# Attention of an eight-core trunk kernel: every matmul in two halves of 64 rows, one step of scores and one of values an entry

**Profiler page.** The page is one execution under the profiler, slowest core; times in us unless marked ns, Lnnn a source line. Parts: engine busy times, 40 slices in busy tenths (PEclk is TensorE's granted clock), DMA queues, the critical chain, the costliest instruction groups (busy, mean ns, idle before and its releaser), DMA issues.

```text
span 1886.3 us, 36149 instructions; the slowest of 8 cores (1875.9 to 1886.3 us)
## 1 busy us (share of the span) xinstructions
PE 1797.9 (95%) x12721; PEld 918.6 (49%) x12721; DVE 924.6 (49%) x1388; ACT 1020.9 (54%) x1350; POOL 355.4 (19%) x570
## 2 busy tenths in 40 slices
PE   1899999998999999999999998999999999999996
PEld 0544545444555555555555554444444444444443
DVE  7246575633232323321111116567767767766766
ACT  1465565565777777777777775333433434434432
POOL 1136464550000000000000003031221221311311
PEclk9999999998999999999999999999999999999999
DMA  9943534136554334301010022031121220320211
GB/s 255 218 143 118 167 128 140 66 92 163 115 144 113 77 107 110 88 21 40 10 41 10 7 77 93 1 112 62 51 90 49 87 90 35 101 90 23 90 45 46
DMA packets 62002, 165.62 MB, mean 88 GB/s; under 512 B 8706, under 2 KB 26114, under 8 KB 61570
## 3 DMA queue, kind: packets, MB, share of 16 engines
q1 hardware_dynamic: 56546, 149.41, 24.6%
q0 software_dynamic: 5280, 13.90, 4.6%
q10 hardware_dynamic: 2, 0.01, 0.0%
HBM read 131.82 MB, written 45.36 MB: 94 GB/s over the span
## 4 chain that ended last, share of the span: by engine, by line
PE 88%; DMA 4%; DVE 3%; POOL 2%; issue 2%; ACT 1%; SPq 1%; DVEq 0%; POOLq 0%; ACTq 0%
PE ps_D L902 13%; PE ps_C L994 5%; PE ps_B L732 5%; PE ps_A L732 5%; PE ps_C L836 4%; PE ps_A L836 4%; PE ps_B L836 4%; PE ps_A L994 3%; PE ps_B L994 3%; PE ps_A L1020 3%; PE ps_B L959 3%; PE ps_D L722 3%; PE ps_C L846 3%; PE ps_A L846 3%; PE ps_B L846 2%; PE ps_B L1020 2%
## 5 line engine op out<-in xcount | busy, mean ns | idle before, releaser
L902 PE MATMUL ps_D<-sb_KR,sb_P 128*128 128x129 bf16 x4416 | 303.2, 220 | 0.3 <-ACT sb_P L1112 0.3
L902 PEld LDWEIGHTS ps_D<-sb_KR,sb_P 128*128 128x128 bf16 x4416 | 261.5, 98 | 79.9 <-issue 74.7
L1112 ACT ACTIVATE sb_P<-ps_C 128x1024 bf16<-128x1024 f32 x187 | 190.9, 1021 | 70.6 <-PE ps_C L846 66.5
L1112 ACT ACTIVATE sb_P<-ps_A 128x1024 bf16<-128x1024 f32 x185 | 188.9, 1021 | 60.7 <-PE ps_A L846 59.5
L1112 ACT ACTIVATE sb_P<-ps_B 128x1024 bf16<-128x1024 f32 x180 | 183.7, 1020 | 60.4 <-PE ps_B L846 58.3
L1828 POOL TENSOR_SCALAR sb_rt<-sb_ms 128x1 f32<-128x1 f32 x120 | 52.1, 434 | 833.9 <-ACT sb_sq L1113 757.5
L836 PE MATMUL ps_C<-sb_QA,sb_KT 128*128 128x512 bf16 x374 | 112.0, 381 | 7.5 <-DMA sb_QP<-qp_d 4.0
L836 PE MATMUL ps_A<-sb_QA,sb_KT 128*128 128x512 bf16 x370 | 110.4, 380 | 4.0 <-ACT sb_P L1112 1.8
L1546 DVE RECIPROCAL sb_rcp<-ps_D 128x4 f32<-128x4 f32 x40 | 7.3, 182 | 212.1 <-PE ps_D L902 212.1
L836 PE MATMUL ps_B<-sb_QA,sb_KT 128*128 128x512 bf16 x360 | 107.4, 380 | 1.9 <-DVE sb_R L1615 1.1
L732 PE MATMUL ps_A<-sb_hT,sb_W_in 128*128 128x512 bf16 x480 | 108.5, 379 | 0.5 <-ACT sb_W_in L1112 0.5
(11 more groups left out here) (240 smaller groups left out, 3001.0 us busy)
## 6 DMA issues: line engine op xcount, KB each, us to landing
sb_X<-xs SPq DMA_DIRECT2D x32, 512.0 KB, 8.4
sb_adar<-w_adaT SPq DMA_DIRECT2D x32, 512.0 KB, 5.2
sb_Y<-xs SPq DMA_DIRECT2D x32, 512.0 KB, 5.0
ys<-sb_Y SPq DMA_DIRECT2D x32, 512.0 KB, 3.2
sb_adas<-w_adaT SPq DMA_DIRECT2D x16, 512.0 KB, 12.0
sb_Wi<-w_inc POOLq DMA_DIRECT2D x8, 768.0 KB, 7.8
sg_d<-sb_sgA SPq DMA_DIRECT2D x10, 512.0 KB, 4.4
qa_d<-sb_qab SPq DMA_DIRECT2D x10, 512.0 KB, 2.7
```

The costliest lines, as they stand in the source:

```text
L902: ins = pe.matmul(DbO[:, c // 2, c % 2, 0:129], pb[:, half * 512 + c * 128:half * 512 + (c + 1) * 128], KR[:, 2 * d["pair"] + half, 0:129] ...
L1112: return act.activation(out=out, in_=in_, func=func, scale=scale, bias=bias)
```

**Timings so far.**

- time, median of 3 runs: 1884.75 us (1884.1 to 1886.55)
- profiled execution, span of the slowest core: 1886.3 us (the cores: 1875.9 to 1886.3)
- busy TensorE matmul / ScalarE / VectorE / GpSimd: 95% / 54% / 49% / 19%
- chain that ended last, by engine: TensorE 88%, DMA 4%, VectorE 3%
- 500 to 600 us: TensorE busy, ScalarE busy, granted clock: 99.58 us, 75.51 us, 1.00
- mean granted clock over the span, slowest core: 0.993

**Computes.**

```python
# keys: 4096 latent tokens + 256 cached ones (latent queries), 256 tokens (prompt queries)
s = (jnp.einsum('bqhd,bkhd->bhqk', q_nope, k_nope, preferred_element_type=jnp.float32)   # 128 deep
     + jnp.einsum('bqhr,bkr->bhqk', q_pe, k_pe, preferred_element_type=jnp.float32))     # 64 deep
p = jax.nn.softmax(s * sm_scale, axis=-1).astype(v.dtype)
o = jnp.einsum('bhqk,bkhd->bqhd', p, v)
mixed = o_a * jax.nn.silu(gate_a)
```

**Patch.** Scores, rotary parts, values, the turning of the output and its product with the value weights are all issued as matmuls of 64 rows, in pairs: one on rows 0 to 63, one on rows 64 to 127, each into another PSUM bank; each bank gets its other half in a second part, after a wait of TensorE for its own first part. The work goes in entries of one step of scores and one of values, two steps behind. The last steps and the last unit's value product keep 128 rows. D is begun by the start flag in place of the zero matmuls; VectorE copies it out raw in float32 and scales from the copy. There are eight buffers of probabilities in place of six. Side work is moved to other steps.

```diff
-            def values(n):
-                d = steps[n]
-                pb = P[n % 6]
+            def score_first(n):
+                g = group_of[n]
...
+                S, k0, qa, qp_ = score_halves(n)
                 for half in range(2):
-                    pe.matmul(S[:, half * 512:(half + 1) * 512], KT[:, 2 * d["pair"] + half, :], qa, start=True,
+                    r0, r1 = half * 64, half * 64 + 64
+                    pe.matmul(S[:, half * 512:(half + 1) * 512], KT[r0:r1, k0 + half, :], qa[r0:r1], start=True,
                               stop=False)
                 for half in range(2):
+                    r0, r1 = half * 64, half * 64 + 64
+                    ins = pe.matmul(S[:, half * 512:(half + 1) * 512], KP[r0:r1, k0 // 2, :], qp_[r0:r1], start=False,
+                                    stop=False)
+                ins.then_inc(s_Sh, 1)
+
+            def score_second(n):
+                S, k0, qa, _ = score_halves(n)
+                pe.wait_ge(s_Sh, n + 1)
+                for half in range(2):
+                    r0, r1, other = half * 64, half * 64 + 64, 1 - half
+                    ins = pe.matmul(S[:, other * 512:(other + 1) * 512], KT[r0:r1, k0 + other, :], qa[r0:r1],
+                                    start=False, stop=True)
                 ins.then_inc(s_S, 1)
...
+            def values_first(n):
+                d = steps[n]
+                pb = P[n % 8]
+                k0 = 2 * d["pair"]
                 if d["i"] == 0:
                     take("D0")
                     take("D1")
-                    for a in range(2):
-                        pe.matmul(DbO[:, a], zer[:, 0:128], zer[:], start=True, stop=False)
+                pe.wait_ge(s_P, n + 1)
+                for key in range(2):
+                    for c in range(2):
+                        for half in range(2):
+                            r0, r1 = half * 64, half * 64 + 64
+                            q0 = key * 512 + (2 * half + c) * 128
+                            ins = pe.matmul(DbO[:, half, c, 0:129], pb[r0:r1, q0:q0 + 128], KR[r0:r1, k0 + key, 0:129],
+                                            start=(d["i"] == 0 and key == 0 and c == 0), stop=False)
+                ins.then_inc(s_Vh, 1)
...
+            def values_second(n):
+                # the same eight matmuls with each half of the rows into the other bank, then s_V
...
+            for e, (scored, valued) in enumerate(entries):
+                for m in scored:
+                    score_first(m)
+                if valued and valued[0] >= 1:
+                    pe.wait_ge(s_V, valued[0])
+                for m in valued:
+                    values_first(m)
+                if e in value_at:
+                    value_first(value_at[e], side_group[("value", e)])
+                for m in scored:
+                    score_second(m)
+                if valued:
+                    pe.wait_ge(s_Vh, valued[-1] + 1)
+                for m in valued:
+                    values_second(m)
+                if e in value_at:
+                    value_second(value_at[e], side_group[("value", e)])
+                if e in turn_at:
+                    turn_o(turn_at[e], side_group[("turn", e)])
...
             def o_norm(d):
                 u = d["u"]
                 v.wait_ge(s_V, d["end"] + 1)
-                if u >= 2:
-                    v.wait_ge(s_oe, u - 1)
-                v.reciprocal(out=rcp[u % 2][:], in_=DbO[:, :, :, 128:129]).then_inc(s_rc, 1)
-                v.wait_ge(s_rc, u + 1)
+                if u >= 1:
+                    v.wait_ge(s_rc, 2 * u)
+                v.tensor_copy(out=oraw, in_=DbO[:, :, :, 0:129]).then_inc(s_oe, 1)
+                v.wait_ge(s_oe, u + 1)
+                v.reciprocal(out=rcp[u % 2][:], in_=oraw[:, :, :, 128:129]).then_inc(s_rc, 1)
+                v.wait_ge(s_rc, 2 * u + 1)
                 if u >= 2:
                     v.wait_ge(s_sb, u - 1)
-                v.tensor_tensor(out=on[u % 2][:].rearrange("p (a c n) -> p a c n", a=2, c=2), in0=DbO[:, :, :, 0:128],
-                                in1=rcp[u % 2][:].broadcast_to([128, 2, 2, 128]), op=ALU.mult).then_inc(s_oe, 1)
+                v.tensor_tensor(out=on[u % 2][:].rearrange("p (a c n) -> p a c n", a=2, c=2), in0=oraw[:, :, :, 0:128],
+                                in1=rcp[u % 2][:].broadcast_to([128, 2, 2, 128]), op=ALU.mult).then_inc(s_rc, 1)
```

More of the change, by code:

```diff
@@ L207, in build_program @@
         mixA = [at(p2, "mixA%d" % i, [128, 512], BF16) for i in range(4)]
+        oraw = at(p2, "oraw", [128, 2, 2, 130], F32)[:, :, :, 0:129]
+        P67 = [at(p2, "P%d" % i, [128, D], BF16) for i in range(6, 8)]
         assert p2[0] <= xreg, (p2[0], xreg)
@@ L212, in build_program @@
         SG = [at(x2, "SG0", [128, 4, 512], BF16), SG1, SG2]
-        P = [at(x2, "P%d" % i, [128, D], BF16) for i in range(6)]
+        P = [at(x2, "P%d" % i, [128, D], BF16) for i in range(6)] + P67
         wr = [w0]
@@ L407, in one_step @@
                               qs=blk % 2 if blk < NBL else 2))
[L410 removed]
         for lu in range(32):
             for i in range(17):
[L413 to L415 removed]
                 one_step(("l", lu), lu, lu % 2, lu // 4, (lu % 4,), None, i, 17)
[L417 removed]
+            if lu % 4 == 2:
                 pu = lu // 4
[L419 removed]
                 one_step(("p", pu), lu, 1 - lu % 2, NBL + pu // 4, (2 * (pu % 2), 2 * (pu % 2) + 1),
@@ L422, in build_program @@
         NS = len(steps)
-        NR = len(rounds)
         by_end = sorted(units.values(), key=lambda d: d["u"])
-        round_of = {n: r for r, members in enumerate(rounds) for n in members}
+        unit_ended = {d["end"]: d for d in by_end}
         step_of = {(d["lu"], d["i"]): n for n, d in enumerate(steps) if d["seq"] is None}
[L427 to L441, removed]
+        entries = []
@@ new lines, in build_program @@
+        pending = []
+        ended = True
+        n = 0
+        while n < NS:
+            if ended:
+                entries.append(((n, n + 1), ()))
+                pending += [n, n + 1]
+                n += 2
+                ended = False
+                continue
+            valued = []
+            while not ended and pending and pending[0] <= n - 2 and len(valued) < 2:
+                valued.append(pending.pop(0))
+                ended = valued[-1] in unit_ended
+            entries.append(((n,), tuple(valued)))
+            pending.append(n)
+            n += 1
+            ended = ended and bool(valued) and unit_ended[valued[-1]]["seq"] is None
@@ new lines, in build_program @@
+        LAST = tuple(pending)
+        NE = len(entries)
+        entry_of = {n: e for e, (scored, _) in enumerate(entries) for n in scored}
+        ends_at = {e: unit_ended[n] for e, (_, valued) in enumerate(entries) for n in valued if n in unit_ended}
+        turn_at, value_at = {}, {}
+        for d in by_end[:-1]:
+            if d["seq"] is None:
+                turn_at[entry_of[step_of[(d["lat"] + 1, 5)]]] = d
+                value_at[entry_of[step_of[(d["lat"] + 1, 8)]]] = d
+            else:
+                turn_at[entry_of[step_of[(d["lat"] + 1, 10)]]] = d
+                value_at[entry_of[step_of[(d["lat"] + 1, 12)]]] = d
@@ new lines, in build_program @@
+        ADA = [(lu, i) for lu in range(2, 21) for i in ((14,) if lu % 4 == 3 else (11, 14))][:32]
+        ada_at = {entry_of[step_of[at]]: a for a, at in enumerate(ADA)}
+        mix_at = entry_of[step_of[(1, 10)]]
+        mods_at = entry_of[step_of[(21, 11)]]
+        table_at = entry_of[step_of[(21, 14)]]
+        diag_at = {entry_of[step_of[(22 + r, 13)]]: r for r in range(8)}
+        row_at = {entry_of[step_of[(22 + r, 15)]]: r for r in range(8)}
+        load_q_at = {entry_of[step_of[(4 * b, 8)]]: b + 1 for b in range(1, NBL - 1)}
@@ L445, in build_program @@
+        load_qp_at = entry_of[step_of[(16, 4)]]
+        first_rows_at = entry_of[step_of[(30, 12)]]
         line = [0, 1, 2]
         group_of, side_group = {}, {}
[L447 to L451, removed]
+        for e, (scored, _) in enumerate(entries):
+            for m in scored:
                 group_of[m] = line.pop(0)
                 line.append(group_of[m])
-            for kind, table in (("turn", turn_at), ("value", value_at), ("row", row_at), ("table", {table_at: 0})):
-                if r in table:
+            for kind, table in (("value", value_at), ("turn", turn_at), ("row", row_at), ("table", {table_at: 0})):
+                if e in table:
@@ L600, in sync_program, with store_mix_a @@
             load_q(1, 1, 1)
-            for n in range(NR + 6):
-                if n in value_at:
[L603 to L612, removed]
+            def store_mix_a(d):
+                u = d["u"]
+                c0, c1 = unit_cols(d["seq"])
+                hh = d["heads"]
+                sp.wait_ge(s_ma, u + 1)
+                if d["seq"] is None:
```

(126 more changed lines are left out.)

94 lines of the change are left out of this document (39 added, 55 removed).

**Effect.** Slower: a run takes 0.56% more time than it did.

The changed kernel took 1895.52 us (median of 4 runs, 1895.24 to 1901.09); the kernel before, on the same chip, 1885.65 us. The ratio is 1.0056 with a 95% interval from 1.0038 to 1.0073: a little slower, by 10 us. All times from here on are of executions in which neither die stood out by a lower granted clock and a longer span. The profiled execution has a span of 1899.1 us on the slowest core, and its cores range from 1881.3 to 1899.1 us, where those of before lie within 10.4 us.

A forecast was written before the change was run, and what follows sets the result against it. TensorE was taken to bound the attention. Removing row switches and zero matmuls saves 68 us, own waits give 31 us back, with some loss at unit ends: net about 50 us off 1885, so 1836 us, between 1808 and 1882.

The forecast's parts named there:

- The sum: Whole kernel: 68 us removed, 31 us back in waits, some loss at unit ends, net about 50 us in 1885: 1836 us.
- some loss at unit ends: Ends of attention units, where the backlog is made up: some loss, given no size of its own.
- The bound: Attention: TensorE is busy nearly without a gap; a step takes 1.21 us, ScalarE needs 1.02 us of it.
- What is removed: Attention: switches of 296 rounds, about 0.2 us each (59 us), and 80 zero matmuls (9 us) go: 68 us.
- Pairs of 64-row matmuls stream as fast as one of 128 rows: Attention matmuls: streamed columns are kept, three pairs of 512 (0.65 us) and eight of 129 (0.46 us), 1.11 us a step.
- The way to a slower kernel that was named: Value pairs, four instructions for two, at 80 ns or more, not 57: costs 102 us, about 1950 us; slower had chance 0.15.
- TensorE's waits for its own first halves cost 60 ns an entry, 31 us: Two added waits in each of some 520 entries, 30 ns lost on average a wait: 31 us back.
- the cover of 0.23 us of values: One own wait an entry has 0.23 us of values ahead, where a 512-column matmul is in flight 0.38 us.
- the fetching of instructions: TensorE's instruction supply: no term in the forecast; more instructions appear only in the slower case, as slower-streaming value pairs.
- The raw copy of the output only moves VectorE's work: VectorE's raw copy of the output: claimed only to move its work, with no time added to the sum.

**Why the prediction was wrong.**

The forecast was 1836 us, 50 us faster, with four chances in five for faster; measured were 1895.5 us, 10 us slower. The main cause: the change removed about 68 us of row switches and zero matmuls, as forecast, and gave back more than that, 48 us (by count) to 59 us (by a run without them) in TensorE's waits for its own first halves and some 23 us in stops for instructions that came late, with the half clock behind some of them.

- **The sum.** It did not come out as written: 68 us removed less 31 us for the waits are 37 us, and some loss at unit ends was to come off that, yet the text went on with 50 us and 1836. Its own terms say 1848 us or a little more. That is 12 us of the miss of 60; the rest is in the terms.
- **The bound.** TensorE bounds the attention, and ScalarE's 1.02 us a step do not. Right: with the waits removed an entry fell from 1.21 to 1.10 us, so nothing else held it at 1.21.
- **What is removed: 68 us of switches between 128 and 64 rows and of zero matmuls.** Right, as far as the runs can tell. Before, the first value matmul came 0.32 us after the last rotary pair, now 0.22. With own waits gone and half as many value instructions the kernel took 1817 to 1820 us, 67 to 70 us less than the kernel before beside it. That this meets 68 so closely is in part luck: in that kernel the groups of values also streamed in 222 ns in place of 229, about 8 us in sum, and on the profiled core TensorE waited 9.3 us for the raw copy, which takes about as much away. On this the Trainium skill, TensorEngine Tiling (Array Packing), Key Properties, says that a change of tiling mode drains TensorE; the trace agrees in that time is lost at each change, about 0.1 us.
- **Pairs of 64-row matmuls stream as fast as one of 128 rows.** Right: eight value matmuls of 64 rows take 0.23 us, 57 ns a pair. The way to a slower kernel that was named, value pairs at 80 ns or more, did not happen. The kernel became slower in another way.
- **TensorE's waits for its own first halves cost 60 ns an entry, 31 us.** This step failed: the mechanism was named, its size was missed. 97 ns are lost in front of the second scores (326 against 229 ns, 387 times) and 14 ns in front of the second values (488 times), 113 ns in 32 entries that have two steps of scores and no values: about 48 us. Taking the waits away, and the second halves to the banks of the first, shortened the attention by 59 us (735.4 to 676.5, medians of the cores) and the kernel to 1842 us; with the banks changed and the waits kept it took 1899 us, so it was the waits. Of the 11 us between 48 and 59 some 7 are less half clock and shorter waits at unit ends in the kernel without waits; the rest is open. The forecast took the cover of 0.23 us of values as nearly enough. The trace after says by how much it was not: from the start of the rotary pair to the start of the second scores 0.54 us pass (1057.55 to 1058.09), and 0.45 us of work stand in between. With another 0.23 us of values put in between, and the waits and the changing banks kept, the second scores came 0.23 us after the values in front of them in place of 0.33, and the kernel took 1868 to 1874 us, 0.6% less than the kernel before.
- **Not in the sum at all: the fetching of instructions.** This is the other step that failed; it was put at nothing. A step became 44 TensorE instructions in place of 24, in the same 1.21 us. In the attention 110 packets of instructions, 16 KB each, came instead of 60, one in 6.7 us, and on each core TensorE stopped 11 to 17 times (no matmul started for more than 0.6 us) until some 2.4 us after the start of a packet, for 15.5 to 27.1 us in sum, against none or one before. With the own waits away and the same columns in 28 instructions an entry in place of 44 the sum fell from 25.2 to 3.1 us. The DMA engines take part: in the changed kernel 87 of the 210 packets that started with them 80% busy or more have a stop behind them, and 24 of the other 670; in the kernel before, under such traffic, 2 of 125. After some stops the clock was granted at 0.50 for 3.4 us; on the slowest core that is 13.7 us of the attention at half clock, about 7 us lost. The prediction counted the instructions, but only as a danger to the interval between matmuls.
- **The raw copy of the output only moves VectorE's work.** A small miss: at unit ends the next values wait for it, 5.0 us in six waits on the slowest core.
- **Do the terms close?** -68 us removed, +48 us own waits as counted, +23 us stops (median of the cores), +5 us raw copy, +4 us half clock (11.9 us of the attention at half clock in place of 3.4, medians) make +12; the attention grew by 9 us. The 59 us of the run without waits cannot stand in place of the 48, as they hold parts of the last two terms. The terms are not independent: a wait that is shortened calls for the instructions sooner, and with the waits covered the stops rose from 22.7 to 29.2 us.

On the stops, the Trainium skill, Runtime: NRT & Kernel Launch, Instruction fetch mechanics, says that each engine takes its instructions in blocks of 256 by a DMA queue of its own, and that this is mostly hidden. The packets of 16,384 bytes agree. Hidden it was in the kernel before, with one packet in 12.1 us; it was not with one in 6.7 us, above all where the DMA engines were busy.

What stays open is how busy DMA engines make a packet late. One packet in eight has a stop behind it; these start a median of 8.7 us after the one before, the others 6.3 us after it, so they start late and are not only slow. No run took all the traffic away: 13 of 55 MB less took away 5 of 23 us.

**What to carry to other kernels.**

TensorE's wait for its own result was met here about half a microsecond after the start of the last pair of 512 columns: count what streams in between, that pair included, in us, and put more than that there (0.68 us did, 0.45 us did not), or the wait costs about what a switch of rows does. When a change splits matmuls, count the instructions a microsecond as well as the columns, and look at the DMA traffic beside them: 20 a microsecond ran here with hardly a stop, 36 had a stop behind four packets in ten under busy DMA engines. And when two costs of like size are exchanged, measure the new one by itself before you forecast a gain from the old one.

**What the runs showed of the hardware.**

- Waits that have long been met are not free in front of short matmuls: two ahead of each value matmul of 129 columns stretched the interval from 57 to 173 ns at a granted clock of 1.00, and the kernel from 1885 to 2446 us, with 140 to 174 us of the attention at half clock in it. One wait ahead of a group of eight or sixteen, met in time, costs nothing that can be seen.
- TensorE can stop in the middle of a group of matmuls that wait for nothing, for 0.6 to 4.4 us in the changed kernel, and mostly go on 2.2 to 2.7 us after an instruction packet started; the profile calls it "issue". Most stops came where there were both many instructions (one packet in 6 to 7 us) and DMA engines 80% busy or more: with at most one of the two 0 to 8% of the packets had a stop behind them, with both 37 to 66%. The stop at 700 us was followed by 3.4 us at a granted clock of 0.50, from 1.0 us after work went on.
- Two matmuls of 64 rows on different halves of the array keep 57 ns a pair at 129 columns, as one of 128 rows does, and a PSUM bank took first one half and then the other without a cost of its own.
